# A decay gate's two narrow matmuls: rank-16 output in one corner of TensorE, or in four 32-column groups

### What does this kernel compute?

```python
# layer 0, gated linear attention (h: RMS-normed tokens x 1024; 4 heads, dk 128, dv 256)
q, k, v, gate, a_low = split(h @ w_in)            # a_low has only 16 columns
gate_logit = a_low @ w_a_up + b_a_up              # 16 -> 4 * 128
log_a = log_sigmoid(gate_logit) / 16              # decay of each token, head and key
o, state = gla_chunked(q, k, v, log_a, state0)    # S_t = diag(a_t) S_{t-1} + k_t v_t
x = x + (rmsnorm(o) * silu(gate)) @ w_out
# layer 1, chunked token-mixing MLP, then a final RMSNorm
```

### Which lines change?

The eight matmuls of `gla_alow` go round four 32-column groups: contraction blocks 0 to 3 start the four partial sums in partitions 0-31, 32-63, 64-95 and 96-127, blocks 4 to 7 add to them. `w_alow` gets 32 columns, 16 of them zero. The up-weights come as 128 rows, with the 16 rows repeated at partitions 0, 32, 64 and 96, the bias in row 16 and zeros elsewhere, so that the second matmul adds the four partial sums. VectorE adds a column that is 1 at partition 16 and 0 elsewhere, in place of a copy; GpSimd clears the zero columns of `w_alow` instead of setting `aT` to one.

```diff
-    gwau_d = din("waug_rows", [17, 512])
+    gwau_d = din("waug_rows", [128, 512])
-    w_alow = pa.alloc([8, 16], BF16)
+    w_alow = pa.alloc([8, 32], BF16)
...
         def gla_alow(t):          # TensorE
             for kt in range(8):
-                done = pe.matmul(ps[0:16, 0:128], lhsT=w_alow[:, kt, :], rhs=hT_buf(t)[:, kt, :], start=(kt == 0), stop=(kt == 7))
+                r = slice(32 * (kt % 4), 32 * (kt % 4) + 32)
+                done = pe.matmul(ps[r, 0:128], lhsT=w_alow[:, kt, :], rhs=hT_buf(t)[:, kt, :], start=(kt < 4), stop=(kt >= 4),
+                                 skip_group_check=True)
...
         def gla_gate_up(t):       # TensorE
             for h in range(4):
-                done = pe.matmul(ps[:, h * 128:(h + 1) * 128], lhsT=waug[0:17, h * 128:(h + 1) * 128], rhs=aT[t % 2][0:17, :],
+                done = pe.matmul(ps[:, h * 128:(h + 1) * 128], lhsT=waug[:, h * 128:(h + 1) * 128], rhs=aT[t % 2],
                                  start=True, stop=True)
...
-        act.dma_start(out=waug_st[0:17, :], in_=gwau_d).then_inc(wau_in, 16)
+        act.dma_start(out=waug_st[:, :], in_=gwau_d).then_inc(wau_in, 16)
...
         def cast_alow():          # VectorE
             dve.wait_ge(alow_in, 16)
-            dve.tensor_tensor(out=w_alow[:, :, :], in0=alow_st.rearrange("p (k n) -> p k n", k=8),
+            dve.wait_ge(vec_in, 16)
+            dve.wait_ge(init_pool, 4)
+            dve.tensor_tensor(out=w_alow[:, :, 0:16], in0=alow_st.rearrange("p (k n) -> p k n", k=8),
                               in1=vecT[:, 0:8].unsqueeze(2).to_broadcast([128, 8, 16]), op=ALU.mult).then_inc(alow_w, 1)
         def init():               # VectorE
             dve.wait_ge(wau_in, 16)
-            dve.tensor_copy(out=waug[0:17, :], in_=waug_st[0:17, :]).then_inc(init_dve, 1)
+            dve.tensor_copy(out=waug[:, :], in_=waug_st[:, :]).then_inc(init_dve, 1)
...
         def gla_alow(t):          # VectorE
             dve.wait_ge(alow_pe, t + 1)
-            if t < 2:
-                dve.wait_ge(init_pool, 4)
-            else:
+            if t >= 2:
                 dve.wait_ge(gu_pe, t - 1)
-            dve.tensor_copy(out=aT[t % 2][0:16, :], in_=banks[bk("alow", t)][0:16, 0:128]).then_inc(alow_dve, 1)
+            dve.tensor_scalar(out=aT[t % 2], in0=banks[bk("alow", t)][:, 0:128], scalar1=vecT[:, 34:35], scalar2=None,
+                              op0=ALU.add).then_inc(alow_dve, 1)
...
         for i in range(2):        # GpSimd
-            pool.memset(aT[i][0:17, :], 1.0).then_inc(init_pool, 1)
+            pool.memset(w_alow[:, 4 * i:4 * i + 4, 16:32], 0.0).then_inc(init_pool, 1)
```

More of the change, by code:

```diff
@@ L87, in build @@
     bsx_d = din("bs_rows", [2, D])
-    vec_d = din("vecs", [128, 34])
+    vec_d = din("vecs", [128, 35])
     const_d = din("consts", [128, NCD])
@@ L1062, in y_rs @@
             act.activation(out=frsb[t % 2], in_=frsb[t % 2], func=AF.Exp, scale=-0.5).then_inc(frs_act, 1)
-        act.dma_start(out=vecT[:, 0:34], in_=vec_d).then_inc(vec_in, 16)
+        act.dma_start(out=vecT[:, 0:35], in_=vec_d).then_inc(vec_in, 16)
         act.dma_start(out=alow_st[:, :], in_=alow_d).then_inc(alow_in, 16)
-        act.dma_start(out=waug_st[0:17, :], in_=gwau_d).then_inc(wau_in, 16)
+        act.dma_start(out=waug_st[:, :], in_=gwau_d).then_inc(wau_in, 16)
         act.wait_ge(init_pool, 5)
@@ L1731 @@
     consts = _consts()
+    waug_rows = np.zeros((128, 512), np.float32)
+    for j in range(4):
+        waug_rows[32 * j:32 * j + 16] = f(gla_w_a_up)[0]
+    waug_rows[16] = f(gla_b_a_up).reshape(512)
+    ones_row = np.zeros((1, 128), np.float32)
+    ones_row[0, 16] = 1.0
     vecrows = np.concatenate([f(norm_g).reshape(16, 128), f(gla_g_onorm).reshape(2, 128),
-                              f(cmlp_ln_b).reshape(8, 128), f(norm_final).reshape(8, 128)], axis=0)
+                              f(cmlp_ln_b).reshape(8, 128), f(norm_final).reshape(8, 128), ones_row], axis=0)
     bs = f(cmlp_b_spatial)[0]
@@ L1738 @@
         "w_alow": np.ascontiguousarray(f(gla_w_in)[0][:, 3 * D:].reshape(8, 128, 16).transpose(1, 0, 2).reshape(128, 128)),
-        "waug_rows": np.ascontiguousarray(np.concatenate([f(gla_w_a_up)[0], f(gla_b_a_up).reshape(1, 512)], axis=0)),
+        "waug_rows": waug_rows,
         "cmlp_ln_g": f(cmlp_ln_g).reshape(D),
```

### What did one profiled run look like?

One profiled execution on the slowest core, in us unless ns is written; L12 is line 12 of the kernel. 1 busy time (PEld: TensorE's weight loads), 2 busy tenths in 40 slices (PEclk: granted clock), 3 DMA queues, 4 the chain that ended last, 5 costly groups with the idle time before them and its releaser, 6 DMA issues.

```text
span 632.3 us, 20226 instructions; the slowest of 8 cores (626.4 to 632.3 us)
## 1 busy us (share of the span) xinstructions
PE 592.0 (94%) x7370; PEld 465.7 (74%) x7370; DVE 422.6 (67%) x887; ACT 350.9 (56%) x704; POOL 263.9 (42%) x300
## 2 busy tenths in 40 slices
PE   1889988999999999999999899999999999999984
PEld 1538546777667777778777788888888888888874
DVE  3664847677766677574666887777777777777753
ACT  3563566568766667763667525555555555555441
POOL 3442933133132333243555135555555555555440
PEclk9988999999999999999999899999999999999997
DMA  8974644555777676276468930022222222220001
GB/s 237 328 256 153 194 166 183 174 173 153 216 197 211 158 178 162 84 151 151 63 132 208 269 135 3 35 69 73 74 76 77 96 68 80 72 68 36 36 35 67
DMA packets 33714, 83.73 MB, mean 132 GB/s; under 512 B 11329, under 2 KB 11969, under 8 KB 33618
## 3 DMA queue, kind: packets, MB, share of 16 engines
q1 hardware_dynamic: 20256, 71.84, 34.4%
q0 software_dynamic: 4608, 8.39, 8.8%
q10 hardware_dynamic: 8754, 2.22, 2.9%
HBM read 61.99 MB, written 26.74 MB: 140 GB/s over the span
## 4 chain that ended last, share of the span: by engine, by line
PE 87%; DVE 6%; issue 3%; ACT 2%; DMA 1%; POOLq 0%; DVEq 0%; POOL 0%; ACTq 0%
PE ps L427 47%; PE ps L421 26%; PE ps L481 1%; PE ps L579 1%; PE ps L543 1%; PE ps L473 1%; PE ps L644 1%; PE ps L433 1%; PE ps L546 1%; DMA main<-x 1%; PE ps L553 1%; PE ps L523 1%; PE ps L586 1%; DVE main L1428 1%; PE ps L490 1%
## 5 line engine op out<-in xcount | busy, mean ns | idle before, releaser
L427 PE MATMUL ps<-main 128*128 128x128 bf16 x5440 | 316.7, 220 | 9.0 <-DVE main L1324 3.5
L427 PEld LDWEIGHTS ps<-main 128*128 128x128 bf16 x5440 | 309.1, 98 | 13.0 <-issue 9.9
L421 PE MATMUL ps<-main 128*128 128x512 bf16 x816 | 191.3, 385 | 0.5 <-DVE main L1178 0.4
L421 PEld LDWEIGHTS ps<-main 128*128 128x128 bf16 x816 | 78.7, 99 | 85.5 <-issue 5.8
L1596 POOL TENSOR_TENSOR main<-main 128x512 f32<-128x512 f32 (+2 forms) x90 | 75.1, 835 | 63.3 <-ACT main L923 54.7
L1634 POOL TENSOR_TENSOR main<-main 128x512 f32<-128x512 f32 (+2 forms) x48 | 39.3, 820 | 108.1 <-ACT main L1054 103.6
L971 ACT ACTIVATE main<-ps 128x512 bf16<-128x512 f32 x34 | 20.1, 595 | 80.7 <-PE ps L421 79.4
L1608 POOL TENSOR_TENSOR main<-main 128x512 f32<-128x512 f32 x17 | 18.6, 1094 | 97.3 <-DVE main L1253 86.5
L929 ACT ACTIVATE main<-ps,main 128x128 f32<-128x128 f32 x34 | 12.4, 365 | 78.9 <-PE ps L473 76.5
L1253 DVE TENSOR_TENSOR_SCAN main<-main 128x512 f32<-128x512 f32 x17 | 22.3, 1310 | 38.6 <-ACT main L939 38.6
L1414 DVE TENSOR_TENSOR main<-ps,main 128x512 f32<-128x512 f32 x34 | 23.4, 691 | 35.9 <-PE ps L427 35.9
(11 more groups left out here) (116 smaller groups left out, 757.7 us busy)
## 6 DMA issues: line engine op xcount, KB each, us to landing
main<-w_gla SPq DMA_DIRECT2D x32, 512.0 KB, 8.8
main<-x SPq DMA_DIRECT2D x17, 512.0 KB, 7.1
y<-main SPq DMA_DIRECT2D x17, 512.0 KB, 5.0
main<-st SPq DMA_DIRECT2D x16, 512.0 KB, 4.5
x_kept<-main SPq DMA_DIRECT2D x16, 512.0 KB, 5.3
sts<-main SPq DMA_DIRECT2D x16, 512.0 KB, 3.4
main<-w_cmlp POOLq DMA_DIRECT2D x32, 256.0 KB, 7.8
main<-x_kept SPq DMA_DIRECT2D x16, 512.0 KB, 4.3
```

Source lines behind the costliest of these rows:

```text
L421: done = pe.matmul(ps[:, 0:512], lhsT=hT[:, kt, :], rhs=w3[:, kt, :], start=(kt == 0), stop=(kt == 7))
L427: done = pe.matmul(ps[:, n * 128:(n + 1) * 128], lhsT=w3[:, kt, n * 128:(n + 1) * 128], rhs=hT[:, kt, :], start=(kt == 0), stop=(kt == 7))
```

### How fast was the old version?

| | |
|---|---|
| time, median of 3 runs (lowest to highest) | 635.87 us (635.65 to 636.61) |
| time of the profiled execution | 633.83 us |
| its span, slowest core (all cores) | 632.3 us (626.4 to 632.3) |
| granted TensorE clock, mean of that core | 0.985 |
| busy, share of the span: TensorE, weight loads | 592.0 us, 94%; 465.7 us, 74% |
| busy, share of the span: VectorE, ScalarE, GpSimd | 67%, 56%, 42% |
| chain that ended last, shares by engine | TensorE 87%, VectorE 6%, issue 3%, ScalarE 2%, DMA 1% |
| in it, the gate's two blocks | line 481: 1%; line 490: 1% |
| DMA rate in the first three of 40 slices | 237, 328, 256 GB/s |

### Did it help?

The kernel now needs 1.1% less time.

| | before | after |
|---|---|---|
| median of the timed runs | 636.24 us (635.65 to 636.62, 4 runs) | 629.03 us (628.60 to 629.41, 4 runs) |
| ratio, 95% interval | | 0.9887 (0.9870 to 0.9904) |
| time of the profiled execution | 633.83 us | 629.40 us |
| span of its slowest core (all cores) | 632.3 us (626.4 to 632.3) | 627.9 us (623.4 to 627.9) |

The kernel is faster by 7.2 us, 1.1%. Some executions of either kernel, with two or more cores at a granted clock of 0.81 to 0.95, take 647 us or more; all times, ratios and counts here leave them out. The page of the kernel after: its span, TensorE's line of busy time, and the chain that ended last.

A forecast was written before the change was run, and what follows sets the result against it. TensorE was taken to set the pace in tiles 5 to 16. Savings of 0.4 us per tile over 12 tiles, 4.8 us, less 0.8 for the start and 0.3 leakage, left 3.7 net: 632.2 us, range 629.6 to 635.6.

The forecast's parts named there:

- leakage: Allowance for part of the tiles' saving not reaching the end: 0.3 us off the 4.8 us sum.
- The first block's gain: Gate's eight short matmuls in four column groups: at least 0.14 us, taken as 0.2 us per tile, both surcharges kept.
- 36 ns a pair: Floor for a weight load with its short matmul, from eight pairs taking 0.29 us elsewhere, against 54 ns.
- The second block's gain: Gate's second matmul on 128 rows instead of 17: loses two surcharges, 0.1 + 0.1 = 0.2 us per tile.
- The surcharge of 0.1 us on either side: On TensorE, the price of going into and out of a partial array, about 0.11 us each.
- TensorE sets the pace: Tiles 5 to 16: TensorE busy 49.72 of 50 us, so what the gate blocks give up reaches the end nearly whole.
- VectorE's step between the blocks: Handles 128 lanes instead of 16 over the same 128 columns; given no cost.
- The larger up-weights: Load grows from 35 to 262 KB ahead of the first tile's scaling; the start may slip by 0.8 us.

### Why was the prediction wrong?

The prediction had the direction and the blocks that save time, and gave 632.2 us with a range from 629.6; the time was 629.03, a gain of 7.2 us where 3.7 were forecast. Its sum was 4.8 us for twelve tiles at 0.4 us (0.2 for each of the two gate blocks), less 0.8 for a later start and 0.3 for leakage. What the tiles gave comes to 4.4 us, which alone would have stayed inside the range. The step that failed is the one from there to the time of the kernel: the sum has no term for what a core, the slowest of eight above all, carries besides, and that fell too.

- **Main cause, shown.** The two short blocks take less of TensorE in each tile: eight matmuls in four column groups 0.23 us instead of 0.54, four matmuls on 128 rows 0.22 instead of 0.32, and the matmul behind them 0.11 instead of 0.21. From tile 5 to tile 16 all eight cores are 4.1 us shorter (209.7 to 205.6, from first gate block to first gate block); tile 16 itself adds 0.3, its second block's 0.2 being lost to a wait on VectorE. With the groups alone (second matmul on 17 rows, so that three of the four partial sums are left out) the stretch from tile 5 to 16 fell by 3.4 us, with the 128-row matmul alone by 0.6 on six of eight cores.
- **The first block's gain, taken as 0.2 us a tile, was mis-sized: 0.31.** The step took the pace of short matmuls behind full 128-column weights (36 ns a pair) as its measure. The groups really run side by side: of 0.23 us some 0.11 is the entry into the partial array, by the prediction's own measure of it, and eight pairs share 0.12, 15 ns each. With all eight in one group the block took 0.55 us, so neither the 32 columns nor the new second matmul did it. The Trainium skill ("TensorE: Matmul & The Clock Gate", Part 3: Packing small matmuls) has column-tiled matmuls run concurrently and gives 2.38 times for three tiles; here 0.43 us of matmul time became 0.12, 3.6 times with four groups and two rounds.
- **The second block's gain of 0.2 us a tile was right on TensorE and counted in few turns.** The surcharge of 0.1 us on either side went as predicted. The Trainium skill ("TensorEngine Tiling (Array Packing)", Key Properties) says that a change of tiling mode drains the engine; the trace agrees, with about 0.11 us at each change. But the step from there, that TensorE sets the pace and so all of it counts, failed: in the turns of tiles 5 to 11, which also update the sample state, a loop from the first half of v through softplus, the casts and the SiLU gate on ScalarE to a PSUM bank that TensorE needs was as long as TensorE's own work, and it passes by the second block. Such a turn went from 18.99 to 18.66 us, a late turn from 17.57 to 17.03. With the second block alone shortened such a turn stayed at 18.99; with one 1.05 us cast per turn taken out of that loop it fell to 18.28. A busy share of 49.72 in 50 us did not show that a second limit stood level with the first.
- **VectorE's step between the blocks, over 128 lanes, was given no cost, and had none.** It took 0.35 us instead of 0.28, and the late turns kept all 0.54 us.
- **The larger up-weights were to delay the start by up to 0.8 us: they did not.** The load was priced by its bytes. The cast of the up-weights started at 12.1 us in the mean over the cores with 35 KB and with 262 KB, and loading only 17 rows in the changed kernel made it no earlier (12.8).
- **Not in the sum at all, and the step that put the time outside the range: what the slowest core adds.** Over 37 executions of the kernel before, the mean core spans 631.6 us and the slowest 635.6; over 8 of the changed kernel 625.7 and 627.7. So the mean core gained 5.8 us, and its distance to the slowest core shrank by another 2.1. The granted clock explains little of it: its mean is 0.9883 before and 0.9895 after, and cores of about equal mean clock are still 4.5 to 6.2 us apart (at 0.988 to 0.990: 631.0 us for 92 cores before, 625.7 for 29 after). A part can be named: in the traces of the kernel before 6 of 16 cores stop for 1.0 to 2.4 us inside the last tile's output projection, always after the same 34 of 64 matmuls, and 1 of 16 in the changed kernel, 0.5 us a core in the mean. Each of these stops fits a block of instructions that arrived late: TensorE went on 0.8 to 1.6 us after a certain 16 KB block had landed by DMA, while on cores without such a stop that block was there 1.2 us or more ahead. The stop goes with the second block more than with the first: 13 of 24 cores stopped where the second matmul takes 17 rows (with the groups and 17 rows 7 of 8, for 0.7 to 3.2 us), 2 of 40 where it takes 128. Why a 17-row matmul should make the block late stays open, and the cores of one execution are not independent of each other. The rest of the 7.2 us, beyond the steady 4.4 and these stops, is not traced to a line.

That the block terms came within 0.7 us of the forecast is partly luck: the first block gave some 1.3 us more than forecast, the second 1.7 less, and the 0.8 for the start and the 0.3 for leakage were not lost.

The profiled execution of the kernel before, at 633.83 us, lay below all of its timed runs there (635.65 to 636.62), and its slowest core had no such stop. Its trace therefore understated what the slowest core usually carries, and the forecast took its prices from it.

### What carries over to other kernels?

A matmul that uses part of TensorE's columns or rows costs its neighbours as well as itself (here 0.1 us on either side): look for a block whose start-to-start time exceeds its matmuls, and for the same excess on the block behind it. Narrow matmuls that add up can be spread over column groups if a following matmul, padded to all rows, adds the partial sums: here that matmul even took 0.22 us instead of 0.32. Before counting a saving on a busy engine once per turn, follow the loop of waits round one turn: work that lies beside that loop is worth nothing there until the other limit is moved. And where the time is that of the slowest of several cores, one trace of one core shows a saving but not what the slowest core adds.

### What did the runs show of the hardware?

Column groups let weight loads overlap: a single one takes 95 ns after and 90 before (medians), but all eight span 0.12 us instead of 0.43, and the four matmuls of a round start 3 to 4 ns apart (tile 10, core 6). The timeline of the weight loads in the kernel after, eight into four groups, then that of the kernel before, eight into one:

```profile
213.46 0.12 PEld L482 LDWEIGHTS ps<-main 128*32 128x32 bf16 x8
```

```profile
253.14 0.43 PEld L481 LDWEIGHTS ps<-main 128*16 128x16 bf16 x8
```

A load of 35 KB and one of 262 KB, issued at the same place among larger ones, were both used at 12.1 us in the mean over the cores: among the large loads the bytes of a small one were not its price.

When a core begins tile 5 varies by up to 5 us within one execution, and goes with its clock: in the first trace of the kernel before, tile 5 began at 117.3 to 120.1 us on the four cores whose granted clock fell to half for a while ahead of it, at 115.4 to 116.1 on the four others. TensorE by stretches (columns: us, busy, granted clock, DMA share, GB/s), two cores of the same execution of the kernel before:

```profile
30.00:43.90 13.90, 10.98 (x63) 1.00 0.80 260
43.90:50.70 6.80, 6.80 (x18) 0.50 0.68 257
```

```profile
30.00:43.90 13.90, 12.01 (x66) 1.00 0.86 286
43.90:50.70 6.80, 6.80 (x68) 1.00 0.76 198
```

The first is core 3, granted half the clock (1.2 of 2.4 GHz) in the second stretch after the full clock in the first, where TensorE had been busy for 10.98 of 13.90 us; its tile 5 began at 120.1 us. The second is core 1, busy for 12.01 us in the first stretch and at the full clock in both, with tile 5 at 115.6. The changed kernel has both kinds of cores too.

TensorE stopped at one fixed matmul of its program with no semaphore to wait for, for up to 3.2 us, on some cores and not on others, and always when the same 16 KB block of instructions had landed late: it went on 0.8 to 1.6 us after the landing. The Trainium skill ("Runtime: NRT & Kernel Launch", Instruction fetch mechanics) has instructions fetched by DMA in blocks of 16 KB, with a cost that is mostly hidden. The traces agree on the blocks and show one whose cost was not hidden; no run shows what makes it late.
